# Products into unused sum columns while TensorE waits for normalizations

**Trace summary.** One profiled execution on the slowest core, in us unless ns is written; L12 is line 12 of the kernel. 1 busy time (PEld: TensorE's weight loads), 2 busy tenths in 40 slices (PEclk: granted clock), 3 DMA queues, 4 the chain that ended last, 5 costly groups with the idle time before them and its releaser, 6 DMA issues.

```text
span 2656.6 us, 30449 instructions
## 1 busy us (share of the span) xinstructions
PE 2457.5 (93%) x11896; PEld 1966.5 (74%) x11896; DVE 1598.7 (60%) x1911; ACT 1232.7 (46%) x1362; POOL 181.0 (7%) x182
## 2 busy tenths in 40 slices
PE   6999999999899999899999989899969999999858
PEld 4888888888777787688888888778656666666646
DVE  5776764655667647553323346433369888888843
ACT  3224322223455545442222244432258888888732
POOL 1001000000000000000000100000013212122010
PEclk8999999999999999899999999999969999999969
DMA  6752655542222122122222232123269999999731
GB/s 247 245 190 80 206 174 169 178 156 69 64 64 80 64 80 77 45 68 97 95 96 83 92 100 80 51 68 107 110 229 396 399 396 398 397 401 402 312 123 56
DMA packets 249083, 447.77 MB, mean 169 GB/s; under 512 B 13936, under 2 KB 214540, under 8 KB 222604
## 3 DMA queue, kind: packets, MB, share of 16 engines
q1 hardware_dynamic: 239356, 414.75, 43.5%
q0 software_dynamic: 5344, 18.09, 2.1%
q10 hardware_dynamic: 4272, 13.37, 1.3%
HBM read 429.40 MB, written 16.78 MB: 168 GB/s over the span
## 4 chain that ended last, share of the span: by engine, by line
PE 70%; DMA 10%; DVE 8%; ACT 6%; issue 4%; POOL 0%; ACTq 0%; SPq 0%; POOLq 0%; DVEq 0%
PE pj L2056 17%; PE pj L2058 17%; PE pj L2057 17%; DMA eraw<-in_w_dram 9%; ACT ew_hi L1004 3%; DVE ew_lo L1687 2%; PE pj L2538 2%; PE pj L2540 1%; PE pj L2539 1%; PE M L2155 1%; PE M L2046 1%; PE M L2255 1%; PE M L2530 1%; PE M L2256 1%; ACT w_hi L816 1%
## 5 line engine op out<-in xcount | busy, mean ns | idle before, releaser
L1342 DVE TENSOR_TENSOR w_lo<-raw,w_hi 128x1024 fp32r<-128x1024 f32 (+1 forms) x300 | 356.1, 1219 | 485.3 <-ACT w_hi L816 484.5
L2056 PE MATMUL pj<-h_hi,w_hi 128*128 128x512 f32 x1488 | 599.9, 403 | 23.6 <-DVE w_lo L1342 16.9
L2057 PE MATMUL pj<-h_lo,w_hi 128*128 128x512 f32 x1488 | 583.7, 392 | 0.0
L2058 PE MATMUL pj<-h_hi,w_lo 128*128 128x512 f32 x1488 | 583.7, 392 | 0.0
L1687 DVE TENSOR_TENSOR ew_lo<-eraw,ew_hi 128x2048 fp32r<-128x2048 f32 x198 | 451.9, 2288 | 69.9 <-ACT ew_hi L1004 67.7
L1004 ACT ACTIVATE ew_hi<-eraw 128x2048 fp32r<-128x2048 f32 x198 | 378.6, 1914 | 64.9 <-PE pj L2264 25.4
L816 ACT ACTIVATE w_hi<-raw 128x1024 fp32r<-128x1024 f32 (+1 forms) x300 | 298.8, 1036 | 178.1 <-PE pj L2058 147.4
L2056 PEld LDWEIGHTS pj<-h_hi,w_hi 128*128 128x128 f32 x1488 | 282.4, 190 | 90.8 <-issue 33.0
L2058 PEld LDWEIGHTS pj<-h_hi,w_lo 128*128 128x128 f32 x1488 | 281.7, 189 | 60.9
L2057 PEld LDWEIGHTS pj<-h_lo,w_hi 128*128 128x128 f32 x1488 | 282.5, 190 | 58.7 <-issue 2.2
L2255 PE MATMUL M<-ew_hi,xgT 128*128 128x512 f32 x528 | 212.3, 402 | 1.9 <-DVE xgT L1692 1.9
(11 more groups left out here) (469 smaller groups left out, 3562.9 us busy)
## 6 DMA issues: line engine op xcount, KB each, us to landing
eraw<-in_w_dram SPq DMA_DIRECT2D x198, 1024.0 KB, 11.8
raw<-in_ada_w_dram SPq DMA_DIRECT2D x48, 1024.0 KB, 5.2
raw<-in_f_w_in_dram SPq DMA_DIRECT2D x44, 1024.0 KB, 5.0
raw<-in_w_in_dram SPq DMA_DIRECT2D x20, 1024.0 KB, 5.1
raw<-in_f_w_out_dram SPq DMA_DIRECT2D x16, 1024.0 KB, 5.1
raw<-in_m_w_in_dram SPq DMA_DIRECT2D x16, 1024.0 KB, 5.4
raw<-in_a_w_in_dram SPq DMA_DIRECT2D x12, 1024.0 KB, 5.2
y_rows<-ytok ACTq DMA_DIRECT2D x33, 256.0 KB, 6.4
```

What stands on the lines that cost most here:

```text
L1342: V.send(TN(w_lo[:, q % 4, 0:z - b, :], raw[:, n % 3, b - s0:z - s0, :], w_hi[:, q % 4, 0:z - b, :].bitcast(F32), ALU.subtract), s("lo_rea ...
L2056: mm(o, wh, hi[:, k, :], start=k == 0, stop=False)
L2057: mm(o, wh, lo[:, k, :], start=False, stop=False)
L2058: ins = mm(o, wl, hi[:, k, :], start=False, stop=k == G["nk"] - 1)
```

**Timings so far.**

- median of 3: 2656.74 us (2656.47 to 2657.87)
- profiled execution: 2658.32 us, span 2656.6 us
- granted TensorE clock, mean of the span: 0.967
- TensorE busy: 2457.5 us, 93% of the span
- VectorE busy: 1598.7 us, 60%
- ScalarE busy: 1232.7 us, 46%
- chain that ended last: TensorE 70%, DMA 10%, VectorE 8%, ScalarE 6%, issue 4%

**Task.**

```python
def rms_normalize(x):
    xf = x.astype(jnp.float32)
    xf = xf * lax.rsqrt(jnp.mean(xf * xf, axis=-1, keepdims=True) + EPS)
    return xf.astype(x.dtype)
...
    mod = (jax.nn.silu(c) @ ada_w + ada_b).reshape(bsz, DEPTH, 2, 3, D_MODEL)
    for i in range(DEPTH):
...
        h = rmsnorm(x, norm_g[i, 0]) * (1.0 + scale) + shift
        if i % N_MIXERS == 0:
            y = short_conv_mixer(h, a_w_in[j], a_conv_w[j], a_w_out[j])
        else:
            y = ssd_mixer(h, m_w_in[j], m_conv_w[j], m_conv_b[j], m_dt_bias[j], m_a_log[j],
                          m_d[j], m_norm_g[j], m_w_out[j])
        x = x + gate * rmsnorm(y, norm_g[i, 1])
...
        h = rmsnorm(x, norm_g[i, 2]) * (1.0 + scale) + shift
        y = swiglu_ffn(h, f_w_in[i], f_w_out[i])
        x = x + gate * rmsnorm(y, norm_g[i, 3])
...
        x = x + merged @ w_out[i]
        h = rmsnorm_2(x, g_ffn[i])
        x = x + hier_moe(h, w_grp[i], w_exp[i], w1[i], w3[i], w2[i])
        h = rmsnorm_2(x, g_ple[i])
        x = x + jax.nn.sigmoid(h @ w_pg[i]) * (p[i] @ w_ple[i])
    return rmsnorm_2(x, g_final)
```

**Patch.** A new function waits for the high part of the weight tile that TensorE uses next, and multiplies 128 of its columns by all 256 a given number of times into columns of `M` that hold nothing at that time. Nobody reads the result. It is called at eight places: once in `last_state_group` (18 products), in each of the four `pair`s (28), before and after `ada_rows` (16 and 14), and between the last sums of squares and the groups `pg` (28).

```diff
+            def keep_running(o, q, n):
+
+                pe.wait_ge(s("hi_ready"), q + 1)
+                for _ in range(n):
+                    mm(o, w_hi[:, q % 4, 0, 0:P], w_hi[:, q % 4, 0, :], start=True, stop=True)
+
             def ada_sum(u):
...
                 ssd_ynorm(n)
                 tile_products(g + 1, 5, False)
+                keep_running(M[:, 0, 256:512], groups[g]["subs"][0][0], 18)
...
                     if a == 1:
                         y_sum(r, 1)
                 pe.wait_ge(*read_out(g))
+                keep_running(M[:, 1, 256:512], groups[g + 1]["subs"][0][0], 28)
...
             step(0)
+            keep_running(M[:, 2, 0:256], 0, 16)
             ada_rows()
+            keep_running(M[:, 2, 0:256], 0, 14)
...
                         moe_program()
                         step(6)
+                        keep_running(M[:, 2, 0:256], groups[g + 1]["subs"][0][0], 28)
```

**Predicted.** The prediction took TensorE to bound the kernel, with 70% of the chain that ended last. Its gains behind the waits summed to 11.5 us, less 1.5 us for the next limit, giving 2646.7 us, range 2642 to 2653.

**Effect.** The kernel needs nearly the same time, 0.43% less.

The changed kernel took 2646.04 us (median of 9, 2640.14 to 2652.83) against 2657.87 us before (median of 9, 2654.18 to 2664.73): ratio 0.9957, 95% interval 0.9944 to 0.9970, or 11.8 us less. The profiled executions took 2643.31 us (span 2641.6 us) and 2658.32 us.

What follows compares the result with a forecast made beforehand.

Steps and rivals of the forecast that it cites:

- That the added products fit into the waits: In the four pairs, 28 products fill 3.2 us of a wait averaging 4.8 us, so the clock should hold.
- The strongest way in which the change could have made the kernel slower: Clock stays low through the added products, 28 take 6.2 us and outlast waits: 8 us more, 2665 us; slower 0.05.
- 1.5 us for each place but the start: Gains behind waits: four pairs about 5.5 us together, after the last state group and before the last projections 1.5 us each.
- 3.0 us at the start: At the start, 1.5 us gained on the first products and another 1.5 us on the products with one column.
- 1.5 us off for the next limit: Taken off the sum: behind some places the weight split or the normalization's pace turns part of the gain into waits.

**Why the prediction was right, and where its terms were off.**

**The main cause.** The kernel became 11.8 us faster because TensorE's clock, which used to fall to 0.50 near the end of the waits for normalizations, now stays at 1.00 behind most of them. Behind the wait in the first of the four pairs (the boundaries between layers that run in two halves of the tokens) the granted clock was 0.50 and 0.70 in the two stretches that followed; with the added products it is 1.00. With the same calls, waits and counts but products of 2 columns in place of 256, the clock fell to 0.50 again and the kernel took 2656.99 us, ratio 0.9996 to before. This fits the Trainium skill, page "TensorE: Matmul & The Clock Gate", section "What's actually happening": "the default state is throttled, and activity releases the throttle". The trace agrees and adds that weight loads with hardly a column behind them were not enough: 0.80 in the wait and 0.50 after it.

**That the added products fit into the waits.** This step held. 28 products took 3.7 us (3.2 us were forecast) in the second pair, in a wait of about five microseconds, and 1.73 us were left. The strongest way in which the change could have made the kernel slower was a clock that stays low through the added products, so that they outlast the wait. That did not happen: the clock was 1.00 in the wait of the first pair. What outlasting costs was measured in another way. With 56 products in each pair the clock was 1.00 too, but the first real product of the first pair started 6.9 us after the first added one with no idle time between, and the kernel took 2653.17 us, 7.1 us over the changed one. TensorE worked through all 56 before it turned to the tile that was ready.

**1.5 us for each place but the start.** The prediction let each of the four pairs, the last state group and the last projections give back about 1.5 us. The mechanism held, and in the pairs and before the last projections the size was too small. It was read from the first pair alone, where the lower level lasted about 3 us of products. Four times 1.5 us is 6.0 us, and the sum went by 5.5 us without saying why. The trace of before has the lower level for longer behind the other waits (windows from the first product behind the wait; the clock is the number behind POOL's):

```profile
242.17:245.20 3.03, 3.03 (x14) 3.03 (x15) 3.03 (x8) 1.43 (x3) 0.00 (x0) 0.50 0.49 173
635.54:641.10 5.56, 5.56 (x25) 5.56 (x26) 5.56 (x13) 1.86 (x4) 0.00 (x0) 0.50 0.40 105
1153.96:1159.90 5.94, 5.94 (x26) 5.85 (x27) 5.94 (x15) 2.86 (x6) 0.00 (x0) 0.50 0.25 88
1534.89:1538.80 3.91, 3.91 (x18) 3.91 (x19) 3.91 (x9) 1.44 (x3) 0.00 (x0) 0.50 0.16 41
2570.55:2576.50 5.95, 5.95 (x14) 4.69 (x15) 5.95 (x10) 2.85 (x5) 0.00 (x0) 0.50 0.00 0
```

At 1.00 in place of 0.50 the same work takes half of the time, so 1.5, 2.8, 3.0 and 2.0 us could come back in the four pairs and 3.0 us before the last projections. Measured by how much earlier VectorE's instructions start than in the trace of before, 1.3, 2.1, 2.7 and 1.5 us came back in the pairs, 7.6 us in all where 5.5 us were forecast, and 2.8 us before the last projections. Page "TensorE: Matmul & The Clock Gate" of the Trainium skill, section "Terms", puts the penalty at the time spent at the lower level times the share of the clock that is missing, here a half. The trace agrees as an upper bound: each place gave back 0.2 to 0.7 us less. The calls in the pairs alone made the kernel 7.6 us faster, all the others together 6.1 us. After the last state group 2.7 us came back in the profiled execution of the changed kernel, but 0.8 and 0.3 us in two others with the same 18 products and 1.4 us in one without them, so whether its 1.5 us was too small stays open.

**3.0 us at the start.** The prediction gave 1.5 us to the first products there and 1.5 us to the products with one column. This step failed: in the profiled execution VectorE's instructions were 1.0 us ahead there, and 0.5 and 1.5 us in two others with the same products at the start. The 16 products left TensorE idle for 2.4 us, the clock fell within the products with one column (0.60 on average over them, 0.50 behind them), these took 5.98 us in place of 6.99, and the first products of the first group still began at half speed. With 36 products in place of 16 the products with one column took 3.92 us and the first group began at 1.00. VectorE's instructions were then 4.2 us ahead of the kernel before. But TensorE waited 4.1 us for weights, until 81.9 us, the clock was 0.50 for 3.4 us behind that wait, and at 111 us they were 1.7 us behind the kernel before. So in this one execution holding the clock longer at the start brought nothing that lasted: the load of the weights set the pace there.

**1.5 us off for the next limit.** The prediction took 1.5 us off its sum, for the weight split or the normalization's pace behind some places. Such a term was needed at the start, for the weights. Behind the pairs the lower level lasted 18.4 us in all; of its half, 9.2 us, 1.6 us did not come back. In the second pair the normalization's pace took a part: 4.1 us behind the first real product TensorE's weight loads stood still for 0.52 us until VectorE had made the next `h_lo`, and what TensorE had saved on its products by then, 2.5 us, shrank to 2.0 us. What took the rest was not measured.

So the forecast of 2646.7 us lies near the measured 2646.04 us partly by luck. It was worked out from 2656.74 us, the median of three; from that of nine, 2657.87 us, the measured gain is 11.8 us, where 10.0 us were forecast. Too much at the start and too little in the pairs and before the last projections cancelled in part.

**What to carry to other kernels.**

Where an engine waits a few microseconds for others, look at the granted clock just behind the wait, not only at the wait: at most half of the time that TensorE works at the lower level can be won, and in this kernel products of 256 columns into unused columns won most of it without touching the wait, while products of 2 columns won nothing. Size them so that they end before the wait does, as each product beyond that delays the engine's own queue: 56 in place of 28 in four waits cost 7.1 us. Before spending them at a place, look at what the engine waits for next: at the start of this kernel, with 36 products, a wait for weights and a low clock behind it took back all of the 4.2 us that had been won.

**What the runs showed of the hardware that was not expected.**

Keeping TensorE "busy" was not enough: 28 weight loads and products of 2 columns took 4.04 us in the first pair, more than the 3.7 us of the 28 products of 256 columns in the second pair of the changed kernel, and the clock fell all the same. At the start, 32 products with one column over 3.92 us ended in a fall as well.

The clock falls behind the same wait in one execution and not in another. After the last state group the 18 products left a wait of 1.73 us and a clock of 1.00 in the changed kernel; in the one with 56 products in the pairs, the same 18 left 2.59 us and the clock was 0.57 behind them. Between 680 and 704 us, where nothing was added, the mean clock was 0.88 in the profiled execution of before; the same instructions, some 4.4 us earlier in the changed kernel (675.6 to 699.6 us), ran at 0.98, and with the products of 2 columns at 0.99 (680 to 704 us). In the trace of before TensorE waited 1.90 us for weights, until 695.4 us, and the clock was 0.50 for 3.3 us behind that wait; in the changed kernel it waited 2.38 us at the same place, and the clock stayed at 1.00. The stretch from 666 to 720 us gave 1.6 us, and it gave as much with the products of 2 columns.

By the two traces the changed kernel is 15.0 us ahead at the end. This holds those 1.6 us by chance, and the second pair gained 1.2 us even without products there; the measured medians, 11.8 us apart, are the better figure. The single executions of the changed kernel spread from 2640.14 to 2652.83 us; how much of that is the clock's chance was not measured.
